# Four of eight row-block pairs of the gate/up products by 7 products, with half of the weight sums on GpSimd

**Profile.** How to read it: one execution, slowest core, us unless ns; L and a number is a source line. 1 busy time by engine, 2 the same in 40 slices (tenths; PEclk the granted TensorE clock), 3 DMA queues, 4 the chain that set the end, 5 groups by cost and what they waited for, 6 DMA issues and landing times.

```text
span 2108.8 us, 24305 instructions
## 1 busy us (share of the span) xinstructions
PE 2097.3 (99%) x9578; PEld 1740.2 (83%) x9578; DVE 1499.1 (71%) x1633; ACT 1083.5 (51%) x1318; POOL 34.8 (2%) x47
## 2 busy tenths in 40 slices
PE   9999999999999999999999999999999999999999
PEld 8888888888888888888888888878888888888887
DVE  5466578884788589965556565578885788589964
ACT  6444555553455355545666565465553555355543
POOL 1000000000000000000000001000000000000000
PEclk9999999999999999999999999999999999999999
DMA  8655556555565655555555444546555565555553
GB/s 327 209 174 170 179 170 222 187 200 196 192 211 180 199 200 200 200 194 185 180 179 180 159 167 160 171 144 224 192 199 188 194 216 180 200 195 203 201 188 131
DMA packets 203285, 403.09 MB, mean 191 GB/s; under 512 B 7760, under 2 KB 8368, under 8 KB 202928
## 3 DMA queue, kind: packets, MB, share of 16 engines
q1 hardware_dynamic: 202400, 398.50, 55.6%
q0 software_dynamic: 784, 3.19, 0.4%
HBM read 399.56 MB, written 2.10 MB: 190 GB/s over the span
## 4 chain that ended last, share of the span: by engine, by line
PE 96%; DVE 2%; ACT 1%; issue 1%; DMA 0%; SPq 0%; ACTq 0%
PE acc L1251 17%; PE acc L1255 17%; PE acc L1253 17%; PE acc L1392 13%; PE acc L1394 12%; PE acc L1393 12%; PE tr L1299 2%; PE tr L1394 1%; PE tr L1393 1%; PE tr L1392 1%; DVE w_lo L1017 1%; DMA raw<-in_a_w_in_dram 0%; DVE a_lo L853 0%; PE tr L1362 0%; PE tr L1516 0%
## 5 line engine op out<-in xcount | busy, mean ns | idle before, releaser
L1017 DVE TENSOR_TENSOR w_lo<-raw,w_hi 128x1024 fp32r<-128x1024 f32 x400 | 480.3, 1221 | 227.9 <-ACT w_hi L637 227.9
L637 ACT ACTIVATE w_hi<-raw 128x1024 fp32r<-128x1024 f32 x400 | 412.6, 1055 | 352.1 <-PE acc L1255 256.8
L1392 PE MATMUL acc<-w_hi,a_hi 128*128 128x512 f32 x896 | 350.7, 391 | 3.2 <-DVE w_lo L1017 3.2
L1394 PE MATMUL acc<-w_hi,a_lo 128*128 128x512 f32 x896 | 348.9, 389 | 0.0
L1393 PE MATMUL acc<-w_lo,a_hi 128*128 128x512 f32 x896 | 348.6, 389 | 0.0
L1251 PE MATMUL acc<-w_hi,h_hi 128*128 128x512 f32 x696 | 271.6, 390 | 0.0
L1255 PE MATMUL acc<-w_hi,h_lo 128*128 128x512 f32 x696 | 270.9, 389 | 0.0
L1253 PE MATMUL acc<-w_lo,h_hi 128*128 128x512 f32 x696 | 270.8, 389 | 0.0
L1251 PE MATMUL acc<-w_hi,a_hi 128*128 128x512 f32 x640 | 255.1, 399 | 0.8 <-DVE w_lo L970 0.4
L1255 PE MATMUL acc<-w_hi,a_lo 128*128 128x512 f32 x640 | 249.8, 390 | 0.0
L1253 PE MATMUL acc<-w_lo,a_hi 128*128 128x512 f32 x640 | 249.4, 390 | 0.0
(11 more groups left out here) (188 smaller groups left out, 2967.4 us busy)
## 6 DMA issues: line engine op xcount, KB each, us to landing
raw<-in_ffn_w_down_dram SPq DMA_DIRECT2D x88, 1024.0 KB, 5.0
raw<-in_ffn_w_gate_dram SPq DMA_DIRECT2D x46, 1024.0 KB, 5.3
raw<-in_ffn_w_up_dram SPq DMA_DIRECT2D x46, 1024.0 KB, 5.1
raw<-in_ffn_w_gate_dram SPq DMA_DIRECT2D x84, 512.0 KB, 3.9
raw<-in_ffn_w_up_dram SPq DMA_DIRECT2D x84, 512.0 KB, 4.8
raw<-in_a_w_in_dram SPq DMA_DIRECT2D x30, 1024.0 KB, 5.3
raw<-in_a_w_out_dram SPq DMA_DIRECT2D x16, 1024.0 KB, 4.9
raw<-in_w_v_dram SPq DMA_DIRECT2D x16, 1024.0 KB, 5.0
```

The source lines that it names most:

```text
L637: nc.scalar.activation(w_hi[:, m % RING, :, :], raw[:, slot, half * HG:(half + 1) * HG, :], ACT.Copy)\
L1017: nc.vector.tensor_tensor(w_lo[:, m % RING, :, :], raw[:, slot, half * HG:(half + 1) * HG, :], w_hi[:, m % RING, :, :].bitcast(F32), ALU.s ...
L1392: nc.tensor.matmul(bank[:, :], hi, rhs_hi, start=start, stop=False)
L1394: return nc.tensor.matmul(bank[:, :], lo, rhs_hi, start=False, stop=stop)
```

**Timings so far.**

- time, median of 3: 2110.78 us (2110.63 to 2111.22)
- the profiled execution's own time / its span: 2110.95 / 2108.8 us
- busy: PE / DVE / ACT / POOL: 2097.3 / 1499.1 / 1083.5 / 34.8 us
- in the stretch 601 to 642 us, a chunk of gate/up: PE / DVE / ACT: 41.00 / 36.95 / 21.61 us of 41
- ACT cast of a pair's first three operands, L627 128x1536: 1487 ns mean, x64
- DVE third and fourth sum of a pair, L1009 and L1012: 692 ns median each, x64
- ACT copy of P1, L652: 598 ns, x22

**Computes.**

```python
def swiglu_ffn(x, norm_g, w_gate, w_up, w_down):
    h = rms_norm(x, norm_g)
    return (jax.nn.silu(h @ w_gate) * (h @ w_up)) @ w_down

def reference(...):
    for layer in range(DEPTH):
        ...
        x = x + swiglu_ffn(x, ffn_norm[layer], ffn_w_gate[layer], ffn_w_up[layer], ffn_w_down[layer])
    return x
```

**Change tried.** Chunks 1 to 10 of each layer have four pairs (s0 to s3) and eight half groups where they had three and ten; chunk 0 keeps its two pairs. The order of items and loads is rewritten, and the hooks of ScalarE, VectorE and TensorE move by one item. The activation sums grow from three to four pairs (`WINO`). The first instruction of a pair's sums, two of the four, goes from VectorE to GpSimd in chunks 1 to 10; the other two stay. `stop` flags follow the new last item.

```diff
@@ -70,7 +70,7 @@
 
 
 
-    WINO = 3
+    WINO = 4
 
     def items(text):
         return [(w[0], int(w[1:])) for w in text.split()]
@@ -78,8 +78,8 @@
 
     ORDER_1 = items("g2 g3 g4 g5 u2 u3 g6 s0 g7 u4 u5 s1 u6 u7")
     LOADS_1 = [items(w) for w in ("g2 g3", "g4 g5", "u2 u3", "g6 g7", "s0", "u4 u5", "s1", "u6 u7")]
-    ORDER_N = items("g3 g4 g5 g6 s0 g7 u7 s1 u3 u4 s2 u5 u6")
-    LOADS_N = [items(w) for w in ("g3 g4", "g5 g6", "s0", "g7 u7", "s1", "u3 u4", "s2", "u5 u6")]
+    ORDER_N = items("g4 g5 g6 g7 s0 u4 u5 s1 u6 s2 u7 s3")
+    LOADS_N = [items(w) for w in ("g4 g5", "g6 g7", "s0", "u4 u5", "s1", "u6 u7", "s2", "s3")]
 
     def order(c):
         return ORDER_N if c else ORDER_1
@@ -430,7 +430,27 @@
                                     base=0, pattern=[[0, G], [-1, P]], channel_multiplier=1).then_inc(ws_masked, 1)
             pool.wait_ge(mv_ready, 1)
             inverse_root(ln_rstd[:, :], ln_mv[:, :, 1], 1.0, EPS, ln_rstd_ready)
+
+            def pair_sums(layer):
+
+
+                b0 = batches[f"h{layer}"]
+                before = 3 * NC if layer == 0 else 7 * NC + LAYER_LOADS // RAW
+                for p, (c0, c1) in enumerate(PARTS):
+                    for c in range(max(c0, 1), c1):
+
+                        pool.wait_ge(staged, b0 + c - NC)
+                        for q in pairs(c):
+                            n = PAIR_OF[layer, c, q]
+                            slot, count = in_slot(LOAD_OF[layer, c, ("s", q)])
+                            pool.wait_ge(s_split, n)
+                            pool.wait_ge(s_landed[slot], 16 * BOTH_OF[layer, c, ("s", q)])
+                            pool.wait_ge(raw_landed[slot], 16 * (before + count))
+                            nc.gpsimd.tensor_tensor(sums_b[:, 0:2, :], raw[:, slot, 0:1, :].to_broadcast([P, 2, CH]),
+                                                    raw[:, slot, 1:3, :], ALU.subtract).then_inc(s_sums, 1)
+
             norm(1)
+            pair_sums(0)
             norm(2)
             step.inc(nc.gpsimd.memset(mask[:, :, :], 0.0))
             step.wait()
@@ -450,6 +470,7 @@
             for i in range(NC):
                 head_norms(i)
             norm(3)
+            pair_sums(1)
 
 
         @block.scalar
@@ -666,7 +687,7 @@
                         if c == 0:
                             hooks = {("g", 3): [lambda: forms_hi_part(layer)], ("g", 5): [last_save], ("u", 3): [last_lhs]}
                         elif c > c0:
-                            hooks = {("g", 4): [lambda: read_p1(c - 1)], ("g", 5): [lambda: silu(c - 1)],
+                            hooks = {("g", 5): [lambda: read_p1(c - 1)], ("g", 6): [lambda: silu(c - 1)],
                                      ("s", 0): [lambda: hidden_hi(c - 1, c0)]}
                         else:
                             hooks = {}
@@ -997,14 +1018,16 @@
                              7: [lambda c=c: lhs_lo_part(batches["x1"] + c - 1, a_hi, a_lo, HPC * (c - 1), FFN0)]}
                 unit(hg_before["wout"] + 8 * c, hooks)
 
-            def pair_sums(n, slot, both, count):
+            def pair_sums(n, slot, both, count, first_two):
+
 
                 if n:
                     dve.wait_ge(s_split, n)
                 dve.wait_ge(s_landed[slot], 16 * both)
                 dve.wait_ge(raw_landed[slot], 16 * count)
-                nc.vector.tensor_tensor(sums_b[:, 0:2, :], raw[:, slot, 0:1, :].to_broadcast([P, 2, CH]),
-                                        raw[:, slot, 1:3, :], ALU.subtract).then_inc(s_sums, 1)
+                if first_two:
+                    nc.vector.tensor_tensor(sums_b[:, 0:2, :], raw[:, slot, 0:1, :].to_broadcast([P, 2, CH]),
+                                            raw[:, slot, 1:3, :], ALU.subtract).then_inc(s_sums, 1)
                 dve.wait_ge(s_sums, n * 3 + 1)
                 nc.vector.tensor_tensor(sums_b[:, 2, :], sums_b[:, 0, :], raw[:, slot, 2, :], ALU.subtract)\
                     .then_inc(s_sums, 1)
@@ -1062,7 +1085,7 @@
 
                 def sums(c, q):
                     slot, count = in_slot(LOAD_OF[layer, c, ("s", q)])
-                    pair_sums(PAIR_OF[layer, c, q], slot, BOTH_OF[layer, c, ("s", q)], before + count)
+                    pair_sums(PAIR_OF[layer, c, q], slot, BOTH_OF[layer, c, ("s", q)], before + count, c == 0)
 
                 for p, (c0, c1) in enumerate(PARTS):
                     for c in range(c0, c1):
@@ -1071,15 +1094,15 @@
                                      ("g", 5): [first_hooks[0][0]], ("u", 2): [lambda: sums(c, 0)],
                                      ("u", 3): [first_hooks[0][1]], ("u", 4): [lambda: sums(c, 1)]}
                         else:
-                            hooks = {("g", 6): [lambda: sums(c, 0)], ("u", 7): [lambda: sums(c, 1)],
-                                     ("u", 4): [lambda: sums(c, 2)]}
+                            hooks = {("g", 7): [lambda: sums(c, 0)], ("u", 5): [lambda: sums(c, 1)],
+                                     ("u", 6): [lambda: sums(c, 2)], ("u", 7): [lambda: sums(c, 3)]}
                             if c > c0:
-                                hooks[("g", 4)] = [lambda: gate_sums(c - 1)]
-                                hooks[("g", 5)] = [lambda: hidden(c - 1, CHUNK_END[layer, c - 1])]
-                                hooks[("g", 6)].insert(0, lambda: dve.wait_ge(staged, b0 + c - NC))
+                                hooks[("g", 5)] = [lambda: gate_sums(c - 1)]
+                                hooks[("g", 6)] = [lambda: hidden(c - 1, CHUNK_END[layer, c - 1])]
+                                hooks[("g", 7)].insert(0, lambda: dve.wait_ge(staged, b0 + c - NC))
                                 hooks[("s", 0)] = [lambda: hidden_lo(c - 1, c0)]
                             else:
-                                hooks[("g", 6)].insert(0, first_hooks[p][0])
+                                hooks[("g", 7)].insert(0, first_hooks[p][0])
                         for item in order(c):
                             slot, _ = in_slot(LOAD_OF[layer, c, item])
                             if item[0] == "s":
@@ -1402,10 +1425,10 @@
                         tok = slice(t * P, (t + 1) * P)
                         ins = products(acc[s][t], (a_hi[:, kb, tok], a_lo[:, kb, tok]),
                                        w_hi[:, m % RING, k, :], w_lo[:, m % RING, k, :],
-                                       start[t] and k == 0, stop and k == HG - 1)
+                                       start[t] and k == 0, stop[t] and k == HG - 1)
                 ins.then_inc(w_used, 1)
 
-            def pair(n, p, first, last, start_up, tr_read):
+            def pair(n, p, first, last, start_up, tr_read, end):
 
 
                 pe.wait_ge(s_split, n + 1)
@@ -1423,7 +1446,7 @@
                 b11, b22, b21, t1, t3, t2, t4 = ((s_hi[:, f, :], s_lo[:, f, :]) for f in range(7))
                 products(acc[2][0], block(e, 0), *b11, start=first, stop=last)
                 products(acc[0][0], block(o, 0), *b21, start=False, stop=last)
-                products(acc[1][0], form(s4), *b22, start=start_up, stop=False).then_inc(s_used, 1)
+                products(acc[1][0], form(s4), *b22, start=start_up, stop=end).then_inc(s_used, 1)
                 products(acc[2][1], form(s2), *t2, start=first, stop=last)
                 products(acc[0][1], block(o, 1), *t4, start=False, stop=last).then_inc(s_used, 1)
                 if tr_read is not None:
@@ -1463,7 +1486,7 @@
                                     pe.wait_ge(staged, b0 + c - NC)
                             if m == "s":
                                 pair(PAIR_OF[layer, c, q], q, q == 0, q == pairs(c)[-1], "u" not in begun,
-                                     b0 + c if q == 0 else None)
+                                     b0 + c if q == 0 else None, item == order(c)[-1])
                                 begun |= {"up 0"}
                             else:
                                 s = "gu".index(m)
@@ -1471,11 +1494,12 @@
                                     starts = "u" not in begun and "up 0" not in begun, "u" not in begun
                                 else:
                                     starts = ("g" not in begun,) * 2
-                                plain_group(HG_OF[layer, c, item], q, s, starts, item == order(c)[-1])
+                                end = item == [i for i in order(c) if i[0] != "s"][-1]
+                                plain_group(HG_OF[layer, c, item], q, s, starts, (end and item == order(c)[-1], end))
                                 begun |= {m}
                             if item == ("g", 5) and c == 0:
                                 transpose_batch(b0 - 1)
-                            if item == ("g", 4) and c > c0:
+                            if item == ("g", 5) and c > c0:
                                 transpose_batch(b0 + c - 1)
 
                     n = 2 * (c1 - c0)
```

**Effect.** The edit cost 7.3% of the run time.

The kernel after the change takes 2266.19 us (2264.48 to 2266.84, four runs) against 2111.0 us before: ratio 1.0733, 95% interval 1.0718 to 1.0749. It is 155 us slower; the prediction was 2194 us with a range to 2218.

What follows compares the result with a forecast made beforehand. TensorE, busy 99% of the span, was taken to bound the kernel. The terms were summed as 2110.8 - 13.6 + 72 + 13 + 11 = 2194 us, 3.9% slower, range 2170 to 2218.

Steps and rivals of the forecast that it cites:

- TensorE bounds the kernel and 60 matmuls fewer save 13.6 us: Ten of eleven chunks, both layers: 21 matmuls replace 24, 20 x 3 x 0.226 = 13.6 us saved.
- The tail wait: End of a chunk: the next user of the gate banks waits for P1's copy and three sums, 3.6 us twenty times, 72 us.
- The clock: TensorE throughout: matmuls taken to start every 0.226 us, with no term for a lower clock.
- GpSimd's sum: On VectorE's path before s0: once to twice VectorE's 1.22 us; about 2.3 us by the skill, sum about 8 us higher.
- Gaps ahead of the closely spaced pairs s2 and s3: One half group between pairs, 7.46 us against 7.7 of split work: 0.25 to 0.4 us lost forty times, 10 to 16 us.
- Gaps ahead of s0: VectorE's path from hidden product to split, about 0.8 us ahead, gets GpSimd's sum: 0 to 20 us over 16 chunks, counted 11.

**Why the prediction was wrong, and what it had right.**

In what follows s0 to s3 are the four pairs of a chunk, a half group is 12 matmuls on plain weights, and a split is the cast and the subtractions that make a pair's high and low parts.

The main cause of the loss of 155 us is the wait at the end of a chunk. The change put a pair last; its products complete the gate sums, and nothing stands between it and the next user of the gate banks. TensorE waits for one copy and three sums, 3.56 us, 20 times, 71.1 us. With the last pair's products sent to other banks (which gives other up sums), the same matmuls took 2191.6 us in place of 2266.2. With GpSimd out of the way in both, they took 2138.2 in place of 2234.6.

The prediction had this wait. It failed in two other steps: it took TensorE's clock as constant, where the idle waits brought the lower clock and 34.5 us of stretched matmuls; and it put the gaps ahead of s2 and s3 at 13 us, where they measured 41.3, more than half of that from GpSimd's sum, which it had not placed there.

- **TensorE bounds the kernel and 60 matmuls fewer save 13.6 us: right.** Losses read between matmul starts, 168.6 us, less 13.6 give 155.0 us.
- **The tail wait costs 72 us: right, in mechanism and size.** The prediction followed the copy and the three sums in the old trace, where two half groups had covered them, and got 3.6 us a chunk; they measured 3.56, or 71.1 us in all.
- **The clock: missing.** The prediction took matmuls at 0.226 us throughout. After 16 of the 20 idle tails, and after one gap of 1.95 us, the granted clock was 0.5, and the runs of matmuls there are stretched by 34.5 us. With the tail filled with useless matmuls no tail was followed by the lower clock and the kernel took 2254.0 us. By the Trainium skill (TensorE: Matmul & The Clock Gate, "What's actually happening") the array's clock passes half its pulses when TensorE was recently idle and all of them when it was busy; the traces agree, with 0.51 granted behind the first idle tail and 1.00 behind a filled one. Net of what later gaps absorb, the drops cost about 12 us.
- **GpSimd's sum: mis-sized, and placed on too few paths.** It was taken at 1.2 to 2.4 us. It lasted 2.4 us in 20 cases, 16 of which begin during a VectorE subtraction with one input in PSUM, and 3.3 us in 60, all of which begin during one with both inputs in SBUF. VectorE's subtractions with two SBUF inputs that begin while it runs last up to 3.4 us instead of 1.22, while those that read one input from PSUM keep their 0.68 us. By the Trainium skill (SBUF — State Buffer, "Who interferes with whom") a VectorE instruction with two SBUF inputs contends with a GpSimd one that reads SBUF, for a port pair that is an exclusive lock. The traces agree in 60 of the 64 sums that begin during such a subtraction; the other four took 2.4 us. No run removes the overlap and leaves the sum on GpSimd, so this cause of the longer sum is argued and not shown.
- **Gaps ahead of the closely spaced pairs s2 and s3, 13 us: three times too small.** The count of casts and subtractions gave 0.25 to 0.4 us a gap; with all sums on VectorE the gaps are 0.45 us, 17.8 us in all. The other 23.5 us of the measured 41.3 are GpSimd's. Its sum also lies on the way from one split to the next, where the prediction did not count it: ahead of s3 the gap is 1.27 us every time, ahead of s2 about 0.97 in 13 of 20 cases and 0.45 in the rest.
- **Gaps ahead of s0, 11 us: the number held by luck, the reasons did not.** VectorE's slack there was 1.0 us, not 0.8, and GpSimd's sum lengthened its path by 1.2 us (from 7.66 to 8.87). What the prediction missed is that the slack came from TensorE beginning the next chunk 1.9 us after the gate sums were ready; now it begins at once. The gaps measured 11.7 us only because the lower clock slows TensorE on its way there. With the tail filled they were 27.6 us, and with the tail wait gone 31.4.
- **The sum and the range:** the prediction's terms add up to 2193, not 2194, and measured was 2266. Of the 73 us between, the clock is 34.5, the gaps ahead of s2 and s3 28.3, slower starts behind gaps 10 (a term it did not have) and s0 0.7, less 0.9 at the tail: 72.6 us.

**What to carry to other kernels.**

Before an item is moved to the end of a stage, list what waits for its last result, and price that chain against the work left to cover it: here two half groups of 2.7 us each hid 3.6 us, and none did afterwards. When a change makes TensorE wait, add a second term for the lower clock behind each idle stretch, and look for gaps downstream that will absorb part of it, so that neither is simply added. Work moved to an idle engine is only cheap where its result has slack: the same move cost 4.5 us in the old order and 32 to 54 us in the new one.

**What the runs showed of the hardware.**

A 128x1024 fp32 subtraction on GpSimd took 2.4 us, and 3.3 us in the 60 cases that began during a VectorE subtraction with two SBUF inputs (4 more of that kind took 2.4 us, which stays open). Of 88 VectorE subtractions with two SBUF inputs that overlapped it, the 64 that had begun before it lasted the usual 1.22 us and the 24 that began while it ran 1.8 to 3.4 us. The drop to the lower clock did not need the long tail: with the tail wait gone, eight of fourteen idle stretches of 2.02 to 2.07 us were followed by it, and with neither tail wait nor GpSimd sum none of the fourteen of 0.8 to 0.9 us was. Of the stretches of 3.56 us, 16 of 20 were, and 19 of 20 with all sums on VectorE. Taking 31 us of stretched matmuls away gained only 12 us, as TensorE then waited longer ahead of s0.
